# One set of weight tiles for two MLP quarters of layer 0, packed neighbourhood scores, and smaller edits to the norms, the values and the order of work

**Profiler page.** The page is one execution under the profiler, slowest core; times in us unless marked ns, Lnnn a source line. Parts: engine busy times, 40 slices in busy tenths (PEclk is TensorE's granted clock), DMA queues, the critical chain, the costliest instruction groups (busy, mean ns, idle before and its releaser), DMA issues.

```text
span 2353.6 us, 39425 instructions; the slowest of 8 cores (2344.8 to 2353.6 us)
## 1 busy us (share of the span) xinstructions
PE 2234.4 (95%) x13916; PEld 1103.4 (47%) x14170; DVE 1172.6 (50%) x1864; ACT 1093.2 (46%) x1751; POOL 483.6 (21%) x781
## 2 busy tenths in 40 slices
PE   2799999999998999999999999999999999999999
PEld 1364444445544555454444544444554446544444
DVE  2545545544448533544546445574554763345443
ACT  3745464442336467643235456553242665753111
POOL 3111212311115410211122211141111331001000
PEclk9899999999999999999999999999999999999999
DMA  9956988897643774679783786688775155453444
GB/s 206 148 98 123 159 137 134 139 156 120 106 78 60 125 124 73 110 135 162 112 153 56 115 145 120 107 132 145 118 127 95 23 93 93 74 105 72 81 72 116
DMA packets 89167, 267.80 MB, mean 114 GB/s; under 512 B 18192, under 2 KB 23696, under 8 KB 88976
## 3 DMA queue, kind: packets, MB, share of 16 engines
q0 software_dynamic: 76544, 245.17, 63.4%
q1 hardware_dynamic: 12432, 20.09, 2.6%
HBM read 492.41 MB, written 11.67 MB: 214 GB/s over the span
## 4 chain that ended last, share of the span: by engine, by line
PE 87%; issue 3%; DVE 3%; ACT 3%; DMA 2%; POOL 1%; DVEq 0%; ACTq 0%; POOLq 0%
PE psall L729 86%; DMA arena<-ada_w 1%; DVE NT L775 1%; ACT arena L753 1%; ACT RS L753 1%; DVE arena L775 1%; PE psall L737 1%; DVE yT L775 0%; ACT SQ L753 0%; ACT hT L753 0%; DMA WC<-even_w_out 0%; POOL RT L764 0%; DVE arena L764 0%; DMA WC<-mlp_w 0%; POOL hT L801 0%
## 5 line engine op out<-in xcount | busy, mean ns | idle before, releaser
L729 PE MATMUL psall<-arena 128*128 128x512 bf16 (+8 forms) x4930 | 762.3, 303 | 14.7 <-DVE arena L764 5.1
L753 ACT ACTIVATE arena<-psall 128x512 bf16<-128x512 f32 (+5 forms) x666 | 407.4, 626 | 676.8 <-PE psall L729 653.5
L729 PE MATMUL psall<-hT,WC 128*128 128x512 bf16 x2520 | 602.0, 385 | 24.6 <-DVE arena L775 5.4
L775 DVE SCALAR_TENSOR_TENSOR yT<-psall,mod,yT 128x512 f32<-128x512 f32 x480 | 359.0, 749 | 434.9 <-PE psall L729 426.8
L729 PEld LDWEIGHTS psall<-arena 128*128 128x128 bf16 (+2 forms) x4984 | 363.2, 97 | 399.7 <-issue 67.4
L729 PE MATMUL psall<-hT,arena 128*128 128x512 bf16 x2010 | 460.8, 380 | 6.1 <-ACT hT L753 2.6
L775 DVE SCALAR_TENSOR_TENSOR arena<-psall,arena 128x512 bf16<-128x512 f32 x384 | 264.4, 689 | 373.2 <-ACT arena L753 369.0
L729 PEld LDWEIGHTS psall<-hT,WC 128*128 128x128 bf16 x2608 | 249.4, 99 | 312.9 <-issue 47.3
L729 PE MATMUL psall<-arena,WC 128*128 128x512 bf16 x1364 | 320.1, 381 | 10.6 <-DMA WC<-even_w_out 2.8
L729 PEld LDWEIGHTS psall<-hT,arena 128*128 128x128 bf16 x2072 | 198.7, 98 | 235.7 <-issue 10.2
L729 PEld LDWEIGHTS psall<-arena,WC 128*128 128x128 bf16 x1408 | 132.7, 98 | 158.4 <-issue 13.8
(11 more groups left out here) (95 smaller groups left out, 1203.2 us busy)
## 6 DMA issues: line engine op xcount, KB each, us to landing
WC<-mlp_w POOLq DMA_DIRECT2D x128, 512.0 KB, 6.6
arena<-mlp_w POOLq DMA_DIRECT2D x128, 512.0 KB, 6.7
WC<-ada_w POOLq DMA_DIRECT2D x76, 512.0 KB, 7.9
WC<-even_w_in POOLq DMA_DIRECT2D x36, 512.0 KB, 9.0
arena<-ada_w POOLq DMA_DIRECT2D x20, 512.0 KB, 20.7
WC<-even_w_out POOLq DMA_DIRECT2D x16, 512.0 KB, 6.6
WC<-odd_w_in POOLq DMA_DIRECT2D x16, 512.0 KB, 8.3
WC<-odd_w_out POOLq DMA_DIRECT2D x16, 512.0 KB, 5.5
```

Source lines behind the costliest of these rows:

```text
L729: h.matmul(R(out), lhsT=R(lhsT), rhs=R(rhs), start=start, stop=stop, skip_group_check=skip))
L753: return lambda h: h.activation(out=R(out), in_=R(in_), func=func, **kw)
L775: P.add("dve", [lambda h: h.scalar_tensor_tensor(out=R(out), in0=R(in0), scalar=scalar, in1=R(in1), op0=op0, op1=op1)], reads, writes, vdu ...
```

**Old kernel.**

| what | value |
|---|---|
| three timed runs | 2357.21, 2418.38 (median), 2636.38 us |
| profiled execution, its own time | 2355.14 us |
| span of its slowest core (of 2344.8 to 2353.6) | 2353.6 us |
| PE busy | 2234.4 us (95%), 13,916 matmuls |
| PE weight load / DVE / ACT / POOL busy | 1103.4 / 1172.6 / 1093.2 / 483.6 us |
| chain that ended last | PE 87%, issue 3%, DVE 3%, ACT 3%, DMA 2% |
| DMA | 267.80 MB by this core's queues, mean 114 GB/s |
| granted TensorE clock, all cores | 0.992 to 0.994 |

**Task.**

```
h  = rms_norm(y, g1) * (1 + scale1) + shift1          # adaLN, s @ ada_w
even layers: bg, cg, xa, q, k, v = split(h @ w_in, 6)
    a   = bg * short_conv(cg * xa)
    att = dense_attn(q, k, v)             # P: 256 tokens of its own request
    att = na_latent(q, k, v, cache, rpb)  # S: 8 x 16 neighbours of a 16 x 64 grid,
                                          #    and 256 cached keys, in one softmax
odd layers:  pooling || latent attention (MLA), 8 heads, q and k of 96, v of 64
    S sees 256 cached keys and all 1,024 latents
y += gate1 * (concat(a, att) @ w_out)
h  = rms_norm(y, g2) * (1 + scale2) + shift2
y += gate2 * (relu(h @ w1) ** 2 @ w2)     # 1024 -> 4096 -> 1024
```

**Patch.**

- Layer 0's MLP: P runs its quarters 0 and 1 as before; its quarters 2 and 3 are placed with S's MLP, which goes 2, 3, 0, 1, and each weight tile of quarters 2 and 3 is loaded once for both (16 tiles of 512 KB).
- Neighbourhood scores: of a head pair and half of the rows, eight pieces (two of cached keys, six of neighbours) were each scored, exponentiated, multiplied by the bias table and taken to the values. Now there are six score tiles in three turns of two; a tile can hold two pieces beside each other, with one exponential. The matmuls are the same.
- Norms: the squares are added in groups of 1, 3 and 4 chunks, with three matmuls with ones and not four.
- Odd layers' values: 130 columns a head pair, with a column of ones for each head, and not 192 with a shared middle.
- Latent attention of S: two buffers for `ck` and `ql`, and not one; P's `qt` has three.
- The last block's stores are by two chunks, and by one at the end.
- All constants of the schedule (`CF`, `ZN`) are other ones, and the scheduler prices a switch of row tiling on PE.

```diff
@@ -557,12 +561,13 @@
 CPN = sum(n for _, n in CPK)
 
 
-CF = dict(t0=-15.3, cP0=2.2, cS0=129.5, hPa=30.0, hPb=46.3, aBa=-14.1, aBb=60.5, aCa=100.4, aC=0.9, hS0=80.5,
-          aS=(0, 0, 0, 12.3), mPa=(-4.0, 15.1, 0, 17.2), mPb=(1.135, 0.9, 0.897, 1.064), aA=0.596,
-          mS=(0.1, -12.7, -4.6, -1.0), aPa=(0, -20.9, 0, -5.3), aPb=(0.942, 0.772, 0.877, 0.389), aB=0.385)
-ZN = dict(conv=(0, 1, 2, 3, 4, 5, 6, 7), mP=((4, 5, 6, 7), (0, 1, 2, 3, 4, 5, 6, 7), (5, 6, 7), (5, 6, 7)),
-          mS=((0, 1, 2, 3, 4, 5, 6, 7), (0, 1, 2, 3, 4, 5, 6, 7), (5, 6, 7), (3, 4, 5, 6, 7)), pool=(3, 4, 5, 6, 7),
-          out=(3, 4, 5, 6, 7), u=(3, 4, 5, 6, 7), ada=(6, 7), tr=(4, 5, 6, 7))
+CF = dict(joint=(0,), jPa=65.5, jPb=0.314, t0=20.5, cP0=16.4, cS0=133.4, hPa=1.0, hPb=72.4, aBa=-12.5, aBb=51.4,
+          aCa=92.8, aC=0.765, hS0=75.9, aS=(0, 2.4, 9.4, 12.0), mPa=(-6.8, 17.4, -16.0, 16.3),
+          mPb=(1.194, 0.9, 0.864, 1.064), aA=0.392, mS=(12.3, 8.7, -2.3, 9.8), aPa=(127.3, -28.9, 14.7, -20.1),
+          aPb=(0.896, 0.74, 0.877, 0.42), aB=0.427)
+ZN = dict(conv=(5, 6, 7), mP=((4, 5, 6, 7), (0, 1, 2, 3, 4, 5, 6, 7), (5, 6, 7), (4, 5, 6, 7)),
+          mS=((0, 1, 2, 3, 4, 5, 6, 7), (2, 3, 4, 5, 6, 7), (5, 6, 7), (3, 4, 5, 6, 7)), pool=(4, 5, 6, 7),
+          out=(3, 4, 5, 6, 7), u=(2, 3, 4, 5, 6, 7), ada=(6, 7), tr=(6, 7))
 
 
 def build(depth=4):
...
@@ -900,14 +905,17 @@
             m = G.m
             bmw = bmodA[l] if which == 1 else bmodB[l]
             pt = bank(zone if zone is not None else MI)
-            for c in range(4):
-                sq = [Tl(P, SQ), Tl(P, SQ)]
-                for a in range(2):
-                    ACT(sq[a][:], yT[:, 2 * c + a, blk(tb)], AF.Square, [by[tb][2 * c + a]], [sq[a].b], key=key)
-                f = lambda h, sq=sq: h.tensor_tensor(out=R(sq[0][:]), in0=R(sq[0][:]), in1=R(sq[1][:]), op=ALU.add)
-                P.add(("dve", "pool"), {"dve": [f], "pool": [f]}, [sq[0].b, sq[1].b], [sq[0].b],
-                      {"dve": vdur(512, "dve", True), "pool": 0.75}, key=key)
-                MMG([(pt[:], ones[:], sq[0][:], c == 0, c == 3)], [sq[0].b, bconst], [pt.b], key=key)
+            for lo, hi in ((0, 1), (1, 4), (4, 8)):
+                sq = []
+                for c in range(lo, hi):
+                    sq.append(Tl(P, SQ))
+                    ACT(sq[-1][:], yT[:, c, blk(tb)], AF.Square, [by[tb][c]], [sq[-1].b], key=key)
+                    if c == lo:
+                        continue
+                    f = lambda h, x=sq[0], z=sq[-1]: h.tensor_tensor(out=R(x[:]), in0=R(x[:]), in1=R(z[:]), op=ALU.add)
+                    P.add(("dve", "pool"), {"dve": [f], "pool": [f]}, [sq[0].b, sq[-1].b], [sq[0].b],
+                          {"dve": vdur(512, "dve", True), "pool": 1.3}, key=key)
+                MMG([(pt[:], ones[:], sq[0][:], lo == 0, hi == 8)], [sq[0].b, bconst], [pt.b], key=key)
             r, br = rstd_from(pt[:], pt.b, 128, 512, 1.0 / D, key=key)
             if early is not None:
                 tms = [Tl(P, early) for kc in range(8)]
...
@@ -944,12 +951,28 @@
                 bhid.append([[b_[jj * nb + k] for k in range(nb)] for jj in range(8)])
             msk = ar.ring(3 if G.name == "S" else 2, (128, 512), BF16, "msk" + G.name)
             WR = ar.ring(4, (128, 8, 256), BF16, "WB") if G.name == "S" else WC
+            return hid, bhid, msk, WR, zone
+
+        def mlp(G, l, last, bufs=None, quarters=(0, 1, 2, 3), both=None, end=True, k0=0):
+
+            nb = len(G.tbs)
+            hid, bhid, msk, WR, zone = bufs if bufs is not None else mlp_bufs(G, l)
             m = G.m
-            for qd in range(4):
-                hq, bhq = hid[qd % 2], bhid[qd % 2]
+
+            def tile(src, n):
+                if both is None or n not in both:
+                    w = wtile(WR if both is None else both["res"], src[l, n[1]])
+                    if both is None:
+                        return w
+                    both[n] = w
+                return both[n]
+            for pos, qd in enumerate(quarters):
+                K = (k0 + pos) * 8
+                share = both is not None and qd in both["quarters"]
+                hq, bhq = hid[pos % 2], bhid[pos % 2]
                 for t in range(4):
-                    P.key = qd * 8 + t
-                    w = wtile(WR, w1[l, qd * 4 + t])
+                    P.key = K + t
+                    w = tile(w1, (1, qd * 4 + t)) if share else wtile(WR, w1[l, qd * 4 + t])
                     for k, tb in enumerate(G.tbs):
                         for j in range(2):
                             jj = t * 2 + j
@@ -959,12 +982,12 @@
                             mk = Tl(P, msk)
                             ACT(mk[:], pt[:], AF.Square, [pt.b], [mk.b])
                             STT(hq[:, jj, k * 512:(k + 1) * 512], pt[:], 0.0, mk[:], ALU.is_gt, ALU.mult, [pt.b, mk.b], [bhq[jj][k]])
-                P.key = qd * 8 + 4
+                P.key = K + 4
                 ws = {}
 
                 def tile_(k, tb, nq, j):
                     if nq not in ws:
-                        ws[nq] = wtile(WR, w2[l, qd * 4 + nq])
+                        ws[nq] = tile(w2, (2, qd * 4 + nq)) if share else wtile(WR, w2[l, qd * 4 + nq])
                     w = ws[nq]
                     n = nq * 2 + j
                     pt = bank(zone)
@@ -972,23 +995,38 @@
                         [w.b] + [bhq[kc][k] for kc in range(8)], [pt.b])
                     STT(yT[:, n, blk(tb)], pt[:], mod[:, l, 40 + n, m:m + 1], yT[:, n, blk(tb)],
                         ALU.mult, ALU.add, [pt.b, bmodC[l], by[tb][n]], [by[tb][n]])
-                if qd == 3:
+                if end and pos == len(quarters) - 1:
                     for k, tb in enumerate(G.tbs):
-                        P.key = qd * 8 + 4 + k
+                        P.key = K + 4 + k
                         for nq in range(4):
                             for j in range(2):
                                 tile_(k, tb, nq, j)
-                            if last and nq % 2 == 1:
-                                n0 = nq // 2 * 4
-                                STORE(G, [(y_out[:, n0:n0 + 4, blk(tb)], yT[:, n0:n0 + 4, blk(tb)])], by[tb][n0:n0 + 4])
+                            if last and (nq % 2 == 1 or k == len(G.tbs) - 1):
+                                n0 = nq * 2 if k == len(G.tbs) - 1 else nq // 2 * 4
+                                for a, b in ([(n0, n0 + 1), (n0 + 1, n0 + 2)] if nq == 3 and k == len(G.tbs) - 1 else [(n0, nq * 2 + 2)]):
+                                    STORE(G, [(y_out[:, a:b, blk(tb)], yT[:, a:b, blk(tb)])], by[tb][a:b])
                         if not last:
                             norm(G, l + 1, 1, tb, key=P.key)
                     continue
                 for nq in range(4):
-                    P.key = qd * 8 + 4 + nq
+                    P.key = K + 4 + nq
                     for j in range(2):
                         for k, tb in enumerate(G.tbs):
                             tile_(k, tb, nq, j)
+
+        def mlp_first(l):
+
+            pb = mlp_bufs(GP, l)
+            mlp(GP, l, False, pb, (0, 1), None, False)
+            return pb
+
+        def mlp_joint(l, pb):
+            sbufs = mlp_bufs(GS, l)
+            both = {"res": sbufs[3], "quarters": (2, 3)}
+            P.grp = "mP%db" % l
+            mlp(GP, l, False, pb, (2, 3), both)
+            P.grp = "mS%d" % l
+            mlp(GS, l, False, sbufs, (2, 3, 0, 1), both)
 
         def out_proj(G, l, wsrc, lo, blo, hi, bhi, K0, zone):
 
...
 
+        def values_ones(ar, nv):
+
+            V, bl = ar.take((128, nv * 4, 130), BF16, nv + 1, "V")
+            v4 = V.rearrange("p n (s e) -> p n s e", e=65)
+            MEMSET(v4[:, :, :, 64], 1.0, [bl[nv]])
+            return v4, bl[0:nv], bl[nv]
+
         def values(ar, nv):
 
             V, bl = ar.take((128, nv * 4, 192), BF16, nv + 1, "V")
...
-            Vt, vpair, bV, bones, vo = values(ax, nv)
+            Vt, bV, bones = values_ones(ax, nv)
...
-            CK = ax.ring(1, (128, 2, 512), BF16, "ck" + G.name)
-            QL = ax.ring(1, (128, 3, 512), BF16, "ql" + G.name)
-            QK = ax.ring(2, (128, 8, 96), BF16, "qt" + G.name)
+            CK = ax.ring(2 if S else 1, (128, 2, 512), BF16, "ck" + G.name)
+            QL = ax.ring(2 if S else 1, (128, 3, 512), BF16, "ql" + G.name)
+            QK = ax.ring(2 if S else 3, (128, 8, 96), BF16, "qt" + G.name)
...
...
@@ -1512,7 +1550,7 @@
                 conv(j, 10 + j * 2.0)
             if joint:
                 P.grp = "hS0"
-            RG = [[(0, 0, 8, 0, 4), (1, 0, 8, 0, 0), (2, 4, 8, 1, 0)], [(1, 8, 12, 0, 8), (2, 8, 16, 1, 4), (3, 8, 16, 1, 0)]]
+            RG = [[[(0, 0, 8, 0, 4), (2, 4, 8, 1, 0)], [(1, 0, 8, 0, 0)]], [[(2, 8, 16, 1, 4), (1, 8, 12, 0, 8)], [(3, 8, 16, 1, 0)]]]
             kvt = lambda c, b: c // 2 * 4 + b * 2 + c % 2
             qs = lambda a, j: qTm[hv[a], j, :].rearrange("p (r x) -> p r x", x=64)
             for j in range(4):
```

(124 more changed lines are left out.)

**Outcome.** Run time went down by 1.5%.

The changed kernel took 2319.04 us where the kernel before took 2357.15 (medians of the undisturbed executions, three and two; others, with one die's clock held down for the whole run, are left out on both sides). The ratio of their means is 0.9847, 95% interval 0.9808 to 0.9886, which is 36 us less (27 to 45). The forecast was 2327 us in a range of 2295 to 2362.

The account below looks back on a forecast made before the run. The prediction took TensorE, busy for 2234.4 of 2353.6 us, to bound the kernel. Norms 6, packed scores 12, stores 2 and gaps 8 summed to 28 us off 2355, so 2327 us, between 2295 and 2362.

Parts of the forecast that it names:

- TensorE bounds the kernel: Whole kernel: TensorE busy 2234.4 of 2353.6 us, so a gain must come from fewer or cheaper matmuls, or gaps.
- 18 us of cheaper matmuls: The terms for norms, 6 us, and for packed neighbourhood scores, 12 us.
- 10 of stores and gaps: The terms for smaller last stores, 2 us, and for gaps closed in the layers, 8 us.
- Norms, a matmul fewer in each: 24 norms lose one matmul with ones each, at 0.35 us, about 8 us; some hid in gaps, so 6 counted.
- Packed scores, 12 us counted: Neighbourhood scores: grouped matmuls mean fewer turns between half-row and full-row; up to 20 us go, 12 counted.
- 32 us of excess: Neighbourhood score and value matmuls: busy time above a plain matmul's price per column, 14 + 8 + 10 us, perhaps from turns.
- the 80 that I had taken from the diff: Neighbourhood scores: the expected fall in half-row/full-row turns, eight per half of the rows becoming three.
- 59 us of gaps in the layers: TensorE idle time spread over the layers, outside the first 120 us and the end; reordering by new constants closes 8.
- Shared tiles, nothing counted: Shared weight tiles take 8 MB of 267.80 MB from the queues, change no matmul, and give nothing by themselves.
- Stores, 2 us: End of the kernel: smaller last stores take about 2 us of the 5 us idle there.
- The named way to a slower end: Score tiles held in twos make PE wait and the new order opens gaps, about 2375 us; over 2% slower: chance 0.05.

**Why the prediction was right, and where it wasn't.**

The main cause: the edits of the work (packed scores, three matmuls with ones a norm and not four, the values, the buffers, the stores) and the new order of work (the constants and estimates of the schedule, with the shared tiles) pay mostly together. The edits in the old order (old constants, old estimates of durations) took 2365.5 us, 1.0051 of the time of the kernel before, and 1.0009 with the new estimates; the new order with the old work took 2345.1 us, 0.9958; both together took 0.9847, 36 us less. On the median core TensorE's busy time fell by 23 us and its waits by 14. In the old order the waits ate what the work had gained: from 120 us on, TensorE's idle time rose from 45.4 us to 60, where with both together it fell to 31.7. The largest new waits there were for the norms' sums of squares, 2.9 us before, 12.6 with the edits in the old order, and 2.2 with both. Nor is the cheaper work all due to the edits: the new order with the old work had 8 us less of it over the whole span, by fewer turns between kinds of matmul, less time at half clock, and fewer waits, each of which lets the end of a matmul count as work.

- **TensorE bounds the kernel, so a gain is fewer or cheaper matmuls, or closed gaps: right.** Work fell by 22.7 us and idle time by 13.7. Forecast were 18 us of cheaper matmuls and 10 of stores and gaps.
- **Norms, a matmul fewer in each, 6 us counted of 8: right in kind, and the price per matmul was too high.** I had taken 0.35 us each from the group's busy time, which fell from 43.2 to 35.0 us on a core with complete records; but that time holds the end of a matmul after which TensorE waits. By the starts of neighbours one costs 216 ns, so the 24 are 5 us. With the norms' pairs put back alone the kernel took 0.9910 of the time before, and not 0.9847; the gap is 15 us (1 to 28), with 5 us of work and 4 of idle time. That the longer sums could make TensorE wait had no place in the prediction.
- **Packed scores, 12 us counted: the mechanism was right, the evidence wrong.** I had read 32 us of excess from busy time per matmul in the neighbourhood rows. These rows are the same after the change within 2 us (85.0 and 83.2 us on core 1 for the five shapes of scores and values): so they don't hold the price of the turns; the ends of short groups, counted as busy, would explain the excess. The turns show between neighbouring starts, 0.2 us there and back, and fell from 135 to 93, and not by the 80 that I had taken from the diff; that the scheduler still puts other matmuls between the two tiles would explain it, and wasn't tried. That is 8 us. With the scores put back alone the time rose by 24 us (ratio 0.9951; 11 to 38 by the intervals): besides the turns, 7 us of idle time came back, and time at half clock rose from 15.4 to 23.9 us. In the old order the edits together, packing among them, gained nothing that remained, though the turns fell there as well, to 97. So what packing is worth goes by the order too; packing alone in the old order wasn't run.
- **59 us of gaps in the layers, 8 counted as closed: the base was wrong, the sum near.** I had added them up from the slowest core's page, where 254 matmul records were missing, so that 16 us of the idle time were no idle time. On complete cores the gaps after the first 120 us, with the end, were 45 us; 14 closed, 2 of them at the end. They closed most in the odd layers (11.6 and 10.9 to 6.0 and 6.3 us), and with the new order alone just as well (5.1 and 4.5).
- **Shared tiles, nothing counted: not refuted.** Without sharing, all else as changed, the kernel took 0.9885 of the time before: up to 9 us, and within the intervals perhaps nothing. TensorE's work is the same with and without, and 5 us of idle time came back without. Whether that comes from the loads or from P's two quarters standing elsewhere wasn't parted.
- **Stores, 2 us: right**, 5.4 us at the end became 3.6.
- **The named way to a slower end, new gaps from packed tiles held in pairs and from a changed order, for 2375 us, didn't come about.** Something like it came with the edits in the old order (14 us of new idle time, 2365.5 us), but there the packed tiles were the smaller part: waits for sums of squares rose by 10 us, and those for tiles of activations and products, the exponentials and bias products among them, by 5. With the old constants and the new estimates the second kind rose by 14 us, and the kernel took 2356.0 us. (30 us of new gaps on 2355 would be 2385; how 2375 was reached the prediction doesn't say.)

The forecast of 28 us less came near the 36 measured in part by luck: each term was taken at part of its value, two of the values came from busy time that doesn't hold the price, and the errors went both ways. It added its terms, and they don't add: the parts as measured alone, -10 us for the order and +12 for the edits, give about nothing, where 36 us were gained.

Open: which of the constants matter, and what the values' layout and the second buffers give, which were not run alone. Of the 22.7 us of cheaper work, an estimate from the starts of all matmuls gives 5 to the matmuls with ones, 8 to 10 to the turns, 2 to 3 to less time at half clock, and 3 to the ends of matmuls ahead of waits (99 waits of TensorE before, 80 after, at 0.17 us); some 2 to 4 us stay open. Open too is whether the new constants suit just these edits. Only two sets of constants were run, and the 24 and 15 us that came back with one edit undone would also fit an order that any other work disturbs.

**What to carry to other kernels.**

Where a fixed order of work is set by constants and the bounding engine is busy for 95% of the time, a cheaper operation is worth what the order makes of it: here the same edits were 12 us slower in the old order and part of a gain of 36 us in a new one, which with the old work gave 10. So try another order before dropping an edit, and judge an order with the edits in place. Where the waits of such a trial lie points to the edit that the order doesn't suit: here the norms' longer sums.

Before idle time is summed from a profile, compare the number of matmuls with the number of weight loads; where they differ, take another core. The price of a matmul, and of a change of form between matmuls, is read from the starts of neighbours, and not from busy time per form.

**What the hardware showed that I had not expected.**

A turn from full-row to half-row matmuls and back cost 0.2 us in all kernels here, about as much as one matmul of 512 columns (216 ns), and it is paid by whatever stands next. A wait of TensorE of 3 to 6 us costs more than itself: after one the granted clock was 0.50, and eight matmuls of 512 columns took 3.57 us where the next eight of their group took 2.01. The two kernels with 60 us of idle time after the first 120 us had 32.4 and 41.0 us at half clock there, the six with 32 to 45 us from 11.9 to 23.9. Within the six the one doesn't follow the other.
